# Prompt attention: the scores of two 64-dim maps as two 64-row matmuls, one in each half of TensorE's rows

## The edit

Each map's scores are computed from its own 64 partitions of the queries and the keys, without the padded copy. POOL has no work in this stage. The matmuls of the two maps alternate, chunk by chunk of 512 keys, and both masks follow. Both maps now wait together for both exponentials of the step before. On PE, ACT and DVE the loops over the heads are Python loops, so they are unrolled in the program.

```diff
-        NQ = 4
-        qz = sb("qz", [P, NQ, 2, P])
...
-            with eng.Fori(0, H - 1) as r:
+            for r in range(H - 1):
                 for i in range(NT):
                     steps(lambda lag: (r + 1, i - lag) if i >= lag else (r, NT + i - lag))
...
-            @block.gpsimd
-            def _(pool):
-                def take(hd, i):
-                    for m in range(2):
-                        half = slice(QK * m, QK * m + QK)
-                        src = qT[half, bass.ds(hd, 1), i * P:i * P + P].rearrange("p o n -> p (o n)")
-                        last = pool.tensor_copy(qz[half, i % NQ, m, :], src)
-                    last.then_inc(s["qh"], 1)
...
             @block.tensor
             def _(pe):
                 def scores(hd, i):
                     G = hd * NT + i
-                    pe.wait_ge(s["qh"], G + 1)
+                    wait(pe, s["exp"], 2 * G)
+                    for c in range(0, (i + 1) * P, 512):
+                        n = min(512, (i + 1) * P - c)
+                        for m in range(2):
+                            half = slice(QK * m, QK * m + QK)
+                            pe.matmul(S[m][:, c:c + n], qT[half, hd, i * P:i * P + P], kT[half, hd, c:c + n],
+                                      start=True, stop=(c + n < (i + 1) * P))
                     for m in range(2):
-                        wait(pe, s["exp"], 2 * G - 1 + m if not (isinstance(hd, int) and hd + i == 0) else 0)
-                        for c in range(0, (i + 1) * P, 512):
-                            n = min(512, (i + 1) * P - c)
-                            pe.matmul(S[m][:, c:c + n], qz[:, i % NQ, m, :],
-                                      kT[:, bass.ds(hd, 1), c:c + n].rearrange("p o n -> p (o n)"),
-                                      start=True, stop=(c + n < (i + 1) * P))
-
                         pe.matmul(S[m][:, i * P:i * P + P], ident[:], causal[:], start=False,
                                   stop=True).then_inc(s["s"], 1)
...
-                with dve.Fori(0, H - 1) as r:
+                for r in range(H - 1):
                     for i in range(NT):
                         steps(lambda lag: (r + 1, i - lag) if i >= lag else (r, NT + i - lag))
-                    ch.restart()
+                ch.restart()
```

More of the change, by code:

```diff
@@ L727, in prompt_attention @@
         OB = [ps(f"a_o{n}") for n in range(2)]
-        names = ("zero", "qh", "s", "nb", "exp", "w", "t", "te", "o", "oe", "sq", "ss", "sd", "on", "ot", "ote",
+        names = ("s", "nb", "exp", "w", "t", "te", "o", "oe", "sq", "ss", "sd", "on", "ot", "ote",
                  "ch", "tick", "ptick")
```

## The program it belongs to

```python
# 4 heads; each head has two maps (m) of 64 dims; values of 128 dims; all float32
def diff_attention(q, k, v, q_pos, k_pos, lam):
    s = jnp.einsum('bqhmd,bkhmd->bhmqk', q, k).astype(jnp.float32) * (QK_DIM ** -0.5)
    mask = k_pos[None, :] <= q_pos[:, None]
    p = jax.nn.softmax(jnp.where(mask, s, -jnp.inf), axis=-1)
    w = (p[:, :, 0] - lam * p[:, :, 1]).astype(v.dtype)
    return jnp.einsum('bhqk,bkhd->bqhd', w, v)
```

## Where the time went without the edit

| | |
|---|---|
| median of 3 runs | 4287.27 us (4280.51 to 4297.94) |
| the profiled execution | 4277.1 us, its span 4275.3 us |
| PE busy, whole span | 3615.0 us (85%) |
| DVE busy, whole span | 2682.5 us (63%) |
| ACT busy, whole span | 1085.4 us (25%) |
| POOL busy, whole span | 1721.8 us (40%) |
| POOL's memset of the padded tile starts | 409.47 us |
| first score matmul starts | 411.15 us |
| work within 409 to 560 us: PE, DVE, ACT, POOL | 131.57, 106.34, 89.91, 19.48 us |
| POOL's 64 copies into the padded tile | 18.5 us |

### Profiler output for the unedited kernel

The page is one execution under the profiler, slowest core; times in us unless marked ns, Lnnn a source line. Parts: engine busy times, 40 slices in busy tenths (PEclk is TensorE's granted clock), DMA queues, the critical chain, the costliest instruction groups (busy, mean ns, idle before and its releaser), DMA issues.

```text
span 4275.3 us, 43742 instructions
## 1 busy us (share of the span) xinstructions
PE 3615.0 (85%) x13424; PEld 1933.0 (45%) x13424; DVE 2682.5 (63%) x5442; ACT 1085.4 (25%) x2271; POOL 1721.8 (40%) x1506
## 2 busy tenths in 40 slices
PE   6998987767667678774799999999999999998457
PEld 4665743333334345553444444444444444443222
DVE  2434842334333355679587777777787777788775
ACT  1333521322223387780111111111111111110111
POOL 0000100000000056770476666666676666677551
PEclk9999998877887898897899999999999999999778
DMA  3001023555555545222999999999999999999872
GB/s 124 30 27 58 1 75 117 163 168 161 165 165 167 156 164 195 114 116 69 350 398 387 377 385 386 377 375 373 390 382 380 375 379 380 379 378 340 329 256 98
DMA packets 399472, 1037.42 MB, mean 243 GB/s; under 512 B 37885, under 2 KB 131294, under 8 KB 397218
## 3 DMA queue, kind: packets, MB, share of 16 engines
q0 software_dynamic: 165888, 604.05, 36.7%
q1 hardware_dynamic: 208946, 374.27, 26.0%
q10 hardware_dynamic: 24432, 56.63, 3.6%
HBM read 985.68 MB, written 49.09 MB: 242 GB/s over the span
## 4 chain that ended last, share of the span: by engine, by line
PE 44%; DMA 3%; DVE 3%; issue 1%; SPq 1%; POOL 1%; ACT 0%; DVEq 0%
PE e_b L1860 20%; PE e_b L1887 20%; PE e_b L1846 3%; DMA wq<-in_p_prompt 1%; DMA out_y_prompt<-w_room 1%; PE e_b L2072 1%; DVE facc L1992 1%; DMA wq<-in_ple_gate_b 0%; SPq L1833 0%; POOL u L1946 0%; POOL v L1954 0%; DVE u L1964 0%; DMA u<-in_peer_u,idx_all 0%; DVE ln_st L939 0%; DVE w_room L950 0%
## 5 line engine op out<-in xcount | busy, mean ns | idle before, releaser
L1946 POOL DMA_INDIRECT u<-in_peer_u,idx_all x576 | 740.2, 1285 | 460.7 <-DVE act L1964 175.6
L1887 PE MATMUL e_b<-w_room,e_room 128*128 128x512 f32 x2048 | 901.3, 593 | 7.5 <-DVE k_room L1900 7.5
L1860 PE MATMUL e_b<-wq 128*128 128x512 f32 x2048 | 900.1, 592 | 0.0
L1954 POOL DMA_INDIRECT v<-in_peer_v,idx_all x576 | 673.2, 1169 | 430.4 <-DVE facc L1992 164.6
L1964 DVE CUSTOM_DVE_ANT_0 u<-u,xb 128x1024 f32<-128x1024 f32 x576 | 704.5, 1223 | 190.3 <-DMA u<-in_peer_u,idx_all 177.7
L1619 POOL TENSOR_SCALAR u<-iota,e_room 128x128 f32<-128x128 f32 x256 | 275.0, 1082 | 938.2 <-ACT e_room L1601 803.7
L1887 PEld LDWEIGHTS e_b<-w_room,e_room 128*128 128x128 f32 x2048 | 389.6, 190 | 499.1 <-issue 490.0
L1860 PEld LDWEIGHTS e_b<-wq 128*128 128x128 f32 x2048 | 379.2, 190 | 429.0 <-issue 429.0
L1992 DVE SCALAR_TENSOR_TENSOR facc<-v,w,facc 128x1024 f32<-128x1024 f32 x317 | 406.9, 1283 | 2.3
L1853 ACT ACTIVATE wq<-e_b 128x512 f32<-128x512 f32 x256 | 138.9, 595 | 813.1 <-PE e_b L1846 638.7
L1992 DVE SCALAR_TENSOR_TENSOR wq<-v,w,wq 128x1024 f32<-128x1024 f32 x254 | 325.9, 1283 | 0.5
(11 more groups left out here) (333 smaller groups left out, 4047.5 us busy)
## 6 DMA issues: line engine op xcount, KB each, us to landing
w_room<-in_cache_k SPq DMA_DIRECT2D x256, 256.0 KB, 2.9
w_room<-in_cache_v SPq DMA_DIRECT2D x256, 256.0 KB, 3.0
wq<-in_peer_u SPq DMA_DIRECT2D x128, 512.0 KB
w_room<-in_peer_v SPq DMA_DIRECT2D x128, 512.0 KB, 4.3
gate_scratch<-v ACTq DMA_DIRECT2D x16, 2048.0 KB, 6.7
wq<-gate_scratch SPq DMA_DIRECT2D x32, 1024.0 KB
wq<-in_peer_wq ACTq DMA_DIRECT2D x21, 1024.0 KB, 6.1
w_in<-in_w_in SPq DMA_DIRECT2D x20, 512.0 KB, 10.9
```

What stands on the lines that cost most here:

```text
L1860: last = pe.matmul(AQ[c % 2][:, 0:DT], UT[c % 2][:, k, :], x1Td[:, k, :], start=(k == 0), stop=(k == KC - 1))
L1887: last = pe.matmul(OQ[i % 2][b][:], WT[n % 2][:, c, m * P:m * P + P], Vd[(4 * n + c) % NVD][:, b * 512:b * 512 + 512], start=(c == 0), sto ...
L1946: pool.indirect_dma_start(u[x % NU], None, a["peer_u"], bass.IndirectOffsetOnAxis(ap=idx_all[:, t, h, j:j + 1], axis=0)).then_inc(s_u[x % ...
L1954: pool.indirect_dma_start(v[y % NV], None, a["peer_v"], bass.IndirectOffsetOnAxis(ap=idx_all[:, t, h, j:j + 1], axis=0)).then_inc(s_v[y % ...
```

## Expected

It took PE's work and the scores-maxima-exponentials loop as close limits, the loop becoming serial. Four heads less the start gave +10, +20 or +42 us for full, partial or no overlap; likeliest 4300 us, between full and partial, range 4280 to 4328.

## On the chip

The kernel now needs 0.61% more time.

The changed kernel takes 4311.09 us (median of 10 runs, 4304.25 to 4330.89) where the kernel before takes 4292.23 us in the same comparison (10 runs, 4266.65 to 4302.44). The ratio is 1.0061, with a 95% interval of 1.0035 to 1.0087: about 26 us slower. That is the distance of the means (4315.1 and 4288.9 us, 26.2 us apart); the two medians are 18.9 us apart. The profiled execution took 4326.2 us, its span 4324.4 us.

What follows compares the result with a forecast made beforehand.

Steps and rivals of the forecast that it cites:

- the saved PE time: Attention scores on PE: of 61 us of score work, up to 30 us goes if the two halves run side by side.
- 0.21 us per block: PE time for one map's scores per key block, taken from 1.67 us for a seven-block step.
- the 61 us and 30 us: All attention scores: 288 x 0.21 = 61 us of PE time, of which up to 30 us goes with side-by-side halves.
- The longest step: Attention step put at seven blocks: scores, two maxima, one exponential and 1.2 us extra, 5.9 to 6.1 us against 5.11.
- the 1.2 us for masks, scaling and semaphores: Estimated remainder of a seven-block attention step, beside scores, two maxima and one exponential: 1.2 us.
- The head: One attention head, 33.0 us before: about 36 us with full overlap, 39 with partial, 44 with none.
- The loss with full overlap: Attention over four heads, less the start, if the halves overlap fully: +10 us.
- 1.5 us for the start: Start of attention: POOL's first copy delays it by about 1.5 us, which the change removes.
- partial overlap: Score matmul pairs alternating between the halves overlap only in part: 39 us a head, +20 us over four heads.
- The wait as the cause: Attention loop: both maps' scores wait for both exponentials, making it serial; long steps lose 0.8 to 0.9 us each.
- The strongest way to the other side: Attention: PE's throughput is the real limit, the second wait hides behind turns and values, half of 30 us kept: 4270 us.
- The unrolled loops: Loops over the attention heads, unrolled by the change: counted as nothing.

## Afterwards

### Why the prediction was nearly right, and where it was off

The kernel became 0.61% slower (4311.09 us, ratio 1.0061, interval 1.0035 to 1.0087), inside the stated range of 4280 to 4328 us and slower, as forecast. "Within 0.5%" had been held likelier (0.58) than "slower by over 0.5%" (0.36), and the centre was 4300 us, 13 us above the 4287.27 us known then. The interval holds 0.5%, so the runs do not decide firmly between those two.

The main cause of the outcome: with the chunks of the two 64-row halves in turn and both masks behind them, both maps' scores are ready at the same moment, so the loop from scores to maxima to exponentials and back to scores, which the two maps used to walk one after the other (their maxima of seven blocks began 1.73 us apart), became one serial chain. With TensorE's clock held at full by added work, the attention took 142.9 us from its first to its last row maximum, against 126.5 us before: 16.4 us. The other 10.7 us of the loss of 27.2 us came back with that added work, so they are put down to the lower clock. These figures are from one trace of each kernel.

**That the saved PE time would not be kept: right.** The halves run side by side fully, not partly: both maps' scores of seven blocks took 1.77 us together where one map had taken 1.67 us. With the same schedule and padded 128-row matmuls, a step from seven to eight blocks took 7.67 us instead of 6.09. But PE now stands idle for 2.03 us of such a step. (The prediction's 0.21 us per block is not 1.67 / 7, which is 0.24; it fits the 1.72 us from the start of eight blocks of scores to their mask in the trace of the kernel before, and the 61 us and 30 us stand.)

**The longest step: its sum right, in part by luck.** Predicted were 5.9 to 6.1 us from seven to eight blocks, measured 6.09 at full clock (5.11 before). The scores had been put in at 1.5 to 1.7 us, for seven blocks, where this step waits for eight, which took 1.99; the 1.2 us for masks, scaling and semaphores came to 6.09 - 2 x 1.09 - 1.01 - 1.99 = 0.91. The two errors nearly cancel.

**The head: 1 us too short.** A head was predicted at about 36 us with full overlap and takes 37.0 us at full clock. The long steps were to lose 0.8 to 0.9 us each; the four from four blocks on lost 0.98 to 1.17 us, the last step of a head gained 0.37, and the first three changed by 0.15 us at most, as forecast. Part of the missing microsecond can be the change between 64 and 128 rows: with 64-row scores done map by map, the mask's weights no longer load under the running scores, about 0.2 us for each change. The Trainium skill, on its page "TensorEngine Tiling (Array Packing)", section "Key Properties", says that changing the tiling mode drains the TensorE; the traces agree, with the mask starting 1.91 us after the start of eight blocks of 64-row scores, and 1.72 us after the start of as many 128-row ones.

**The loss with full overlap: too small.** The centre of 4300 us rested on an overlap between full (+10 us) and partial (+20 us; 39 us a head less 1.5 us for the start would give 22.5). Overlap was full, and at full clock the loss less the earlier start was 16.4 - 1.35 = 15 us, not 10. The 13 us of the centre came close to that only by leaning towards a partial overlap that did not occur.

**The clock: missing from the sum.** The prediction took every duration at full clock. In the changed kernel PE is busy for only about 4 of 6 us in a long step. The granted clock stayed at 0.50 over the first 20 us, where the kernel before had 1.00 after 9, and was lower again in several long steps (a step of 7.52 us instead of 6.09). With PE matmuls added to the gaps, results unused, the clock stood at 1.00 from 420 us on and the stage became 10.7 us shorter. Of the 25.8 us that the stage lost in the traces, start included, 15 us are 0.35% of the kernel; this term makes them 0.60%. That the outcome still fell inside the range is due to the range's width, not to the reasoning. The Trainium skill describes a related case on its page "TensorE: Matmul & The Clock Gate", section "HAM oscillation — how this bites in real kernels": PE waits for a DMA between bursts and starts each burst cold again. Here the wait is for ACT, and the trace agrees only in part: some bursts were at the lower clock (heads of 41.6, 40.1 and 37.7 us, against 37.0 with filled gaps), others after the same 2.03 us of waiting at 1.00. Gaps are not the whole account either: with the same 64-row matmuls done map by map, the clock was at 0.65 over 20 us in which PE was busy throughout.

**The wait as the cause: enough by itself, but not the only one.** The prediction named the joint wait for both exponentials as what makes the loop serial. Put alone into the kernel before, it costs 23.4 us of the stage (149.9 us, ratio 1.0075). But with the wait split again in the changed kernel, chunks of the two maps still in turn, the steps stayed at 4.92, 5.50 and 6.09 us (ratio 1.0065). There the order of the matmuls is enough: map 0's mask follows map 1's scores, so neither map can be ahead. With both maxima cut to 128 keys the stage fell to 129.2 us (ratio 1.001); with one maximum fewer on the loop and both exponentials on it, the longest step took 5.16 us.

**The strongest way to the other side** (PE's throughput as the real limit, 4270 us) did not happen. It had something true in it: before, PE was busy for 9.3 to 10 of every 10 us. Throughput and the loop were close together as limits, and the change eased the first and tightened the second. The unrolled loops, counted as nothing, were nothing: in the kernel before the first head is unrolled too, and its long steps are within 0.12 us of the looped heads'.

What stays open: no kernel was run that keeps 64-row halves side by side and the maps staggered; whether one pair of PSUM tiles allows both is not shown. Map by map with 64-row matmuls kept the stagger, but changes between 64 and 128 rows four times per step and filled PE fully (37.6 us per head, ratio 1.008). When the clock falls in this stage is open as well. So is whether the stretch at half clock near 2000 us comes more often with the change: it is in the trace of the changed kernel and in four of the six traces of the experiments, one of them with padded matmuls (full 128 rows, the queries of the other map zero), and not in the one trace of the kernel before; but that kernel's runs spread from 4268 to 4310 us on their own.

### What to carry to other kernels

Before making two matmuls run side by side, ask what their being staggered was worth: if the engines behind them serve the two results one after the other, simultaneous arrival puts both services on the loop. When TensorE gets gaps, count also what a lower clock may take (10.7 us here). And neighbouring matmuls should use the same number of rows where they can: each change between 64-row scores and a 128-row mask cost about 0.2 us here.

### What the runs showed of the hardware that I had not expected

- A change between 64-row and 128-row matmuls costs about 0.2 us each way at full clock for fp32: 2.33 us instead of 1.94 for one map of eight blocks and its mask. In the first case the mask's weights load only when the scores are nearly through, in the second 0.43 us ahead of the mask.
- Adding about 1.7 us of PE matmuls whose results nobody reads (1.68 us in the trace) to five of every eight steps, and a little to the first head's first steps, made the stage 10.7 us shorter, with the clock at 1.00.
- The granted clock can stay at 0.50 while PE is busy without a gap: 25.00 of 25 us busy in two windows from 1973 to 2023 us of the changed kernel. The run with both maxima cut to 128 keys shows it too, with 50.00 of 50 us from 1950 us on. What starts such a stretch, no run here shows.
